# Dilated attention of an encoder layer: distance matmuls of two dilations against a VectorE multiplication by exponential tables

## What was changed

The distance matmuls stay for dilation 16 alone. For dilations 4 and 1 ScalarE writes tables exp(-slope x distance) for all heads once, at the start; they lie in DRAM and are loaded for a pair of heads into one of two buffers. In a step of these dilations the exponential is taken of the bare scores, and VectorE multiplies the result in place by the table (`mask`). All jobs of a step get one width, so one activation covers both heads; the step buffers are twice as large. TensorE issues scores two steps ahead of the values. The end of a unit is parted anew: VectorE copies numerators out of PSUM in four pieces of 64 partitions, ScalarE takes logarithms straight from PSUM, and one VectorE multiplication covers both heads. The diff is cut: of functions that are written anew, removed lines stand only in `qk` and in the order of VectorE's work, since the kernel above has them, and waits of other stages, whose counts alone change, are left out.

```diff
+        steps.append((2, 128, [(2 * half + i, 0, 0)]))
+    for a in (2 * half, 2 * half + 1):
+        steps.append((1, 48, [((a, 0), 0, 16), ((a, 3), 80, 0)]))
+        steps.append((1, 64, [((a, 1), 16, 0), ((a, 2), 48, 0)]))
     for i in range(4):
         jobs = []
         for j in range(4 * i, 4 * i + 4):
+            lo = min(max(0, 8 * j - 4), 112)
+            jobs.append((j, lo, lo - (8 * j - 8)))
+        steps.append((0, 16, jobs))
     return steps
+def masked(un, t):
+    return 8 * un + t - 1
...
+        Eh = [at(f"Eh{i}", 7776 + 2560 * i, [128, 1280], BF16) for i in range(2)]
-        PT = [at(f"PT{i}", R0 + 24576 + 1024 * i, [128, 512], BF16) for i in range(4)]
-        o_sb = [at(f"o_sb{i}", R0 + 32768 + 4096 * i, [128, 1024], F32) for i in range(2)]
+        PT = [at(f"PT{i}", R0 + 24576 + 2048 * i, [128, 1024], BF16) for i in range(4)]
+        o_sb = at("o_sb", R0 + 36864, [128, 1024], F32)
...
             def qk(b, hp, hf, t):
...
+                q.wait_ge(T.a_exp, G - 1)
...
-                for hh in range(2):
-                    bank = 4 + 2 * (G % 2) + hh
-                    slope = cI[:, 2 * p - (2 * hp + hh) + 7, :]
-                    if p == 2:
-                        i = mm(pp[:, bank, :], slope, Ab[:, 0:128].unsqueeze(1).broadcast_to([128, 4, 128]), False, True)
-                    for (key, lo, hi, col) in jobs:
-                        if p == 1:
-                            z = lo - (32 * key[1] - 16)
-                            i = mm(pp[:, bank, col:col + 4 * (hi - lo)], slope, Ab4[:, :, z:z + hi - lo], False, True)
-                        elif p == 0:
-                            z = lo - (8 * key - 4)
-                            i = mm(pp[:, bank, col:col + 8 * (hi - lo)], slope,
-                                   Ab1[:, 8 * hf:8 * hf + 8, z:z + hi - lo], False, True)
-                    i.then_inc(T.p_qk, 1)
+                                i = mm(pp[:, bank, c * 8 * n:(c + 1) * 8 * n],
+                                       K1c[rows, key, :, :].rearrange("p s u -> p (s u)"),
+                                       QKTs[rows, hp, 8 * hf:8 * hf + 8, lo:lo + n], c == 0, c == 3)
+                if p == 2:
+                    for hh in range(2):
+                        i = mm(pp[:, 4 + 2 * (G % 2) + hh, :], cI[:, 7 - (2 * hp + hh), :],
+                               Ab[:].unsqueeze(1).broadcast_to([128, 4, 128]), False, True)
+                i.then_inc(T.p_qk, 1)
...
             def pv(b, hp, hf, t):
...
+                if p == 2:
+                    q.wait_ge(T.a_exp, G + 1)
+                    q.wait_ge(T.g_ones, 3 * (b + 1))
+                    if hp > 0:
+                        q.wait_ge(T.d_V16, 64 * (b * 3 + hp))
+                else:
+                    q.wait_ge(T.v_em, masked(un, t))
+                    q.wait_ge((T.d_V1, T.d_V4)[p][sl], 16 * (2 * b + hp // 2 + 1))
+                P = PT[G % 4]
                 for hh in range(2):
                     if p == 2:
+                        q.wait_ge(T.v_ev, 4 * (un - 1) + 2 * t + hh + 1)
+                        q.wait_ge(T.a_nrm, 5 * (un - 1) + 2 * t + hh + 1)
...
                 qk(b, *units[0])
+                qk(b, *units[1])
                 for n in range(80):
-                    if n + 1 < 80:
-                        qk(b, *units[n + 1])
+                    if n + 2 < 80:
+                        qk(b, *units[n + 2])
                     pv(b, *units[n])
...
+            for h in range(8):
+                hp, hh = h // 2, h % 2
+                e.activation(out=Est[:, hp, 256 * hh:256 * hh + 256], in_=distf[:, 128:384], func=AF.Exp,
+                             scale=-(2.0 ** (1 - h))).then_inc(T.a_E, 1)
+                e.activation(out=Est[:, hp, 512:1280].rearrange("p (f h x) -> p f h x", f=2, h=2)[:, :, hh, :],
+                             in_=distf[:, 384:768].rearrange("p (f x) -> p f x", f=2), func=AF.Exp,
+                             scale=-(2.0 ** (-1 - h))).then_inc(T.a_E, 1)
...
+            def exp(un, t):
+                G = un * 10 + t
+                p, n, jobs = STEPS[un % 2][t]
+                q.wait_ge(T.p_qk, G + 1)
+                q.wait_ge(T.p_pv, G - 3)
+                bank = 4 + 2 * (G % 2)
+                if p == 2:
+                    e.activation(out=PT[G % 4][:].rearrange("p (h x) -> p h x", h=2), in_=pp[:, bank:bank + 2, :],
                                  func=AF.Exp).then_inc(T.a_exp, 1)
                 else:
+                    m = len(jobs)
+                    x = 8 * n if p == 0 else 4 * n
+                    e.activation(out=PT[G % 4][:, 0:m * 2 * x].rearrange("p (c h x) -> p h c x", c=m, h=2),
+                                 in_=pp[:, bank:bank + 2, 0:m * x].rearrange("p h (c x) -> p h c x", c=m),
+                                 func=AF.Exp).then_inc(T.a_exp, 1)
+            def logs(un):
+                q.wait_ge(T.p_pv, 10 * (un + 1))
+                q.wait_ge(T.v_y, un)
+                for a in range(2):
+                    cs = slice(512 * a, 512 * a + 512)
+                    e.activation(out=lz[0:64, cs], in_=pp[64:128, a, :], func=AF.Ln).then_inc(T.a_nrm, 1)
+                    e.activation(out=lz[64:128, cs], in_=pp[0:64, 2 + a, :], func=AF.Ln).then_inc(T.a_nrm, 1)
+            def inverse(un):
+                q.wait_ge(T.a_nrm, 5 * un + 4)
+                e.activation(out=lz[:], in_=lz[:], func=AF.Exp, scale=-1.0).then_inc(T.a_nrm, 1)
...
+                        exp(b * 8 + un, t)
+                        if t == 1 and un > 0:
+                            logs(b * 8 + un - 1)
+                        if t == 3 and un > 0:
+                            inverse(b * 8 + un - 1)
+                logs(b * 8 + 7)
                 q.wait_ge(T.g_toep, 8)
                 ut(b, 0)
+                inverse(b * 8 + 7)
                 ut(b, 1)
...
+            def mask(un, t):
+                G = un * 10 + t
+                b, hp, hf = un // 8, un % 8 // 2, un % 2
+                p, n, jobs = STEPS[hf][t]
+                E = Eh[hp % 2]
+                q.wait_ge(T.a_exp, G + 1)
+                q.wait_ge(T.d_E[hp % 2], 16 * (2 * b + hp // 2 + 1))
+                P = PT[G % 4]
+                if p == 1:
+                    Ew = E[:, 0:512].rearrange("p (y u) -> p y u", u=64)
+                    Pw = P[:, 0:16 * n].rearrange("p (c y u) -> p c y u", c=2, u=n)
+                    runs = ((0, 1), (1, 2)) if n == 48 else ((0, 2),)
+                else:
+                    Ew = E[:, 512 + 384 * hf:896 + 384 * hf].rearrange("p (y u) -> p y u", u=24)
+                    Pw = P[:].rearrange("p (c y u) -> p c y u", c=4, u=16)
+                    runs = {6: ((0, 1), (1, 4)), 9: ((0, 3), (3, 4))}.get(t, ((0, 4),))
+                for c0, c1 in runs:
+                    z = jobs[c0][2]
+                    if c1 - c0 == 1:
+                        i = e.tensor_tensor(out=Pw[:, c0], in0=Pw[:, c0], in1=Ew[:, :, z:z + n], op=ALU.mult)
+                    elif p == 1:
+                        Pf = P[:].rearrange("p (c x) -> p c x", c=2)
+                        i = e.tensor_tensor(out=Pf, in0=Pf, in1=E[:, 0:512].unsqueeze(1).broadcast_to([128, 2, 512]),
+                                            op=ALU.mult)
+                    else:
+                        i = e.tensor_tensor(out=Pw[:, c0:c1], in0=Pw[:, c0:c1],
+                                            in1=Ew[:, :, z:z + n].unsqueeze(1).broadcast_to([128, c1 - c0, 16, n]),
+                                            op=ALU.mult)
+                i.then_inc(T.v_em, 1)
             def evacuate(un):
+                q.wait_ge(T.p_pv, 10 * (un + 1))
+                q.wait_ge(T.v_y, un)
+                for a in range(2):
+                    cs = slice(512 * a, 512 * a + 512)
+                    e.tensor_copy(out=o_sb[0:64, cs], in_=pp[0:64, a, :]).then_inc(T.v_ev, 1)
+                    e.tensor_copy(out=o_sb[64:128, cs], in_=pp[64:128, 2 + a, :]).then_inc(T.v_ev, 1)
             def attended(un):
                 hp, hf = un % 8 // 2, un % 2
+                q.wait_ge(T.a_nrm, 5 * un + 5)
+                q.wait_ge(T.v_ev, 4 * un + 4)
+                e.tensor_tensor(out=QKT[:, hp, hf * 1024:(hf + 1) * 1024], in0=o_sb[:], in1=lz[:],
+                                op=ALU.mult).then_inc(T.v_y, 1)
...
-                    if un % 2 == 1 and hp < 3:
-                        fill4(b, hp + 1)
+                    for t in range(2, 10):
+                        mask(un, t)
+                        if t == 4 and un % 8 > 0:
+                            attended(un - 1)
+                        if t == 8 and un % 2 == 1 and hp < 3:
+                            fill4(b, hp + 1)
                     evacuate(un)
                     if un % 2 == 1 and hp < 3:
                         fill1(b, hp + 1)
-                    if un < b * 8 + 7:
-                        attended(un)
...
+            def load_E(b, hp):
+                if hp >= 2:
```

(125 more changed lines are left out.)

50 lines of the change are left out of this document (19 added, 31 removed).

## The computation

```python
def _dilated_band_attention(q, k, v, slopes, window, dilation):
    ...
    s = jnp.einsum('bnqrhe,bnkrhe->bnrhqk', qb, kw)
    rel = jnp.arange(3 * blk)[None, :] - blk - jnp.arange(blk)[:, None]
    ...
    bias = -slopes[:, None, None] * (dilation * jnp.abs(rel)).astype(jnp.float32)[None]
    s = jnp.where(valid[None, :, :, None], s + bias[None, None, None], NEG_INF)
    lse = jax.nn.logsumexp(s, axis=-1)
    p = jnp.exp(s - lse[..., None])
    o = jnp.einsum('bnrhqk,bnkrhe->bnqrhe', p, vw).reshape(B, s_pad, H, E)[:, :S]
    ...

def _dilated_attention(q, k, v, g_q, g_k):
    ...
    results = [_dilated_band_attention(q, k, v, slopes, w, d) for (w, d) in DILATED_PATTERNS]
    lses = jnp.stack([r[1] for r in results], axis=0)
    wts = jax.nn.softmax(lses, axis=0)
    o = sum(wts[i][..., None] * results[i][0] for i in range(len(results)))
    return o.reshape(B, S, D_ATT)
```

## Baseline

| what | value |
|---|---|
| time, median of 3 runs | 3589.74 us (3570.72 to 3960.08) |
| span of the profiled execution, slowest core | 3572.2 us |
| spans of the eight cores | 3542.1 to 3572.2 us |
| granted TensorE clock, median of each die | 0.974 and 0.972 |
| busy, whole span | TensorE 3278.7, ScalarE 1368.5, VectorE 1180.6, GpSimd 1152.5 us |
| busy from 1485 to 1612 us, nearly all of the last attention | TensorE 114.20, ScalarE 109.69, VectorE 31.92, GpSimd 0.17 us of 127 |
| granted clock in that window | 0.96 |
| chain of waits that ended last | TensorE 74%, DMA 6%, issue 5%, GpSimd 5%, ScalarE 4%, VectorE 4% |

### Profiler output for the unedited kernel

The page is one execution under the profiler, slowest core; times in us unless marked ns, Lnnn a source line. Parts: engine busy times, 40 slices in busy tenths (PEclk is TensorE's granted clock), DMA queues, the critical chain, the costliest instruction groups (busy, mean ns, idle before and its releaser), DMA issues.

```text
span 3572.2 us, 71287 instructions; the slowest of 8 cores (3542.1 to 3572.2 us)
## 1 busy us (share of the span) xinstructions
PE 3278.7 (92%) x26848; PEld 2184.9 (61%) x26848; DVE 1180.6 (33%) x1936; ACT 1368.5 (38%) x2578; POOL 1152.5 (32%) x884
## 2 busy tenths in 40 slices
PE   2898789898898789988999999999999999999998
PEld 1345544464445544454677777777777777777776
DVE  1343465326542464326322222222222222222221
ACT  1336744495437744585222222222222222222221
POOL 3565267405670167404122221212122221212121
PEclk7999999999999999999999999999999999999999
DMA  9655265525544275547511111111121111211110
GB/s 171 124 117 116 77 219 123 111 55 200 150 108 105 76 222 121 110 113 254 160 54 42 54 50 58 54 36 54 36 72 42 54 49 41 72 37 54 37 54 30
DMA packets 268673, 331.56 MB, mean 93 GB/s; under 512 B 168384, under 2 KB 214464, under 8 KB 266416
## 3 DMA queue, kind: packets, MB, share of 16 engines
q1 hardware_dynamic: 248352, 288.19, 28.4%
q0 software_dynamic: 19984, 38.80, 7.2%
HBM read 254.76 MB, written 112.03 MB: 103 GB/s over the span
## 4 chain that ended last, share of the span: by engine, by line
PE 74%; DMA 6%; issue 5%; POOL 5%; ACT 4%; DVE 4%; SPq 1%; DVEq 0%; ACTq 0%; POOLq 0%
PE pp L290 73%; DMA s_xt<-x 4%; POOL s_small L1001 2%; ACT s_PT L590 1%; DMA s_wa<-w_ada 1%; DVE s_small L773 1%; DVE s_o_sb L825 1%; ACT s_sqq L570 1%; ACT s_lz L611 1%; SPq L1237 1%; POOL s_zt L1060 1%; DVE s_qkb L797 1%; POOL s_zt L1062 0%; DVE pp L862 0%; PE pp L330 0%
## 5 line engine op out<-in xcount | busy, mean ns | idle before, releaser
L717 ACT ACTIVATE s_sgB<-pp 128x256 f32<-128x256 f32 x704 | 269.9, 384 | 1271.0 <-PE pp L290 1187.1
L290 PE MATMUL pp<-s_h2T,s_wg 128*128 128x256 bf16 x5632 | 732.4, 273 | 3.9 <-DMA s_h2T<-s_hbB 3.9
L290 PE MATMUL pp<-s_h2T,s_wu 128*128 128x256 bf16 x5632 | 731.7, 273 | 0.0
L290 PE MATMUL pp<-s_wd,s_actT 128*128 128x512 bf16 x2816 | 722.2, 379 | 3.6 <-DVE s_actT L944 3.6
L944 DVE TENSOR_TENSOR s_actT<-pp,s_sgB 128x256 bf16<-128x256 f32 x704 | 295.9, 424 | 1262.0 <-ACT s_sgB L717 1201.6
L290 PEld LDWEIGHTS pp<-s_h2T,s_wg 128*128 128x128 bf16 x5632 | 552.0, 98 | 218.5 <-issue 4.4
L290 PE MATMUL pp<-s_w_in_sb,s_hT 128*128 128x512 bf16 x2560 | 580.7, 384 | 55.1 <-DVE s_qkb L797 33.6
L290 PEld LDWEIGHTS pp<-s_h2T,s_wu 128*128 128x128 bf16 x5632 | 552.0, 98 | 64.7
L290 PEld LDWEIGHTS pp<-s_w_in_sb,s_hT 128*128 128x128 bf16 x2560 | 247.1, 99 | 361.7 <-issue 91.1
L290 PEld LDWEIGHTS pp<-s_wd,s_actT 128*128 128x128 bf16 x2816 | 275.5, 98 | 186.8 <-issue 4.1
L1069 POOL TENSOR_TENSOR s_hbB<-s_t1B,s_modm 128x1024 bf16<-128x1024 f32 x64 | 150.4, 2350 | 720.9 <-DVE s_t1B L877 720.9
(11 more groups left out here) (104 smaller groups left out, 3113.4 us busy)
## 6 DMA issues: line engine op xcount, KB each, us to landing
s_xt<-x SPq DMA_DIRECT2D x128, 512.0 KB, 6.1
x1s<-s_xt SPq DMA_DIRECT2D x64, 512.0 KB, 4.3
s_x1b<-x1s SPq DMA_DIRECT2D x32, 1024.0 KB, 5.9
out<-s_ot SPq DMA_DIRECT2D x64, 512.0 KB, 3.0
vscr<-s_v_sb SPq DMA_DIRECT2D x128, 192.0 KB
s_V<-vscr SPq DMA_DIRECT2D x32, 768.0 KB, 8.0
s_wa<-w_ada POOLq DMA_DIRECT2D x12, 1024.0 KB, 33.1
s_V<-vscr SPq DMA_DIRECT2D x48, 192.0 KB, 4.1
```

Source lines behind the costliest of these rows:

```text
L290: return e.matmul(o, lhsT=l, rhs=r, start=st, stop=sp, skip_group_check=True)
L717: e.activation(out=sgB[J % 2][:], in_=pp[:, 4 + J % 4, 0:256], func=AF.Silu).then_inc(T.a_gu, 1)
```

## Timing with the edit

The kernel needs nearly the same time, 0.43% more.

The changed kernel takes 3607.93 us (median of 18 runs) beside 3588.97 us before (18 runs). The ratio is 1.0043, with a 95% interval of 1.0023 to 1.0064: slower by some 15 us.

A forecast was written before the change was run, and what follows sets the result against it. Before, ScalarE and TensorE waited in turn for each other; after, ScalarE was to set the pace. A unit falling from 16.0 to 14.2 us gains 1.8 x 32 = 58 us: 3532 us predicted, range 3480 to 3590.

The forecast's parts named there:

- The price of a unit before, 16.0 us: In the last attention, before the change: four units from 1533.48 to 1597.44, so 16.0 us each; 32 units are 512 us.
- The term of the sum: Gain of each unit (pair of heads, half of the queries, ten steps): 1.8 us, times 32 units, 58 us.
- The price of a unit after, 14.2 us: Unit after the change, ScalarE setting the pace: 13.4 us of its work plus some 0.8 of waiting, 14.2 us.
- The price of the multiplication, 0.6 us: VectorE's added multiplication between exponential and value matmul: 0.6 us for 1024 elements, 5 us a unit.
- that VectorE has room for it: VectorE's work in a unit, with the added multiplication, makes 10 us and fits; two steps of lead hide most latency.
- The way to a slower kernel that was named: Multiplication at 1.22 us makes a unit 16.8 us, the kernel 26 us slower, 3615 us; chance of slower 0.08.

## Review

### Why the prediction was wrong

**The main cause of the slower time, a stage that was not in the sum.** The forecast, 58 us faster, took the gain of one unit (a pair of heads, half of the queries) in the last attention times 32, as if all units were alike. The measured kernel is 0.43% slower, some 15 us, because the first attention is not like the last: GpSimd expands the convolution's tables in it, in multiplications of some 2.04 us, and each holds up VectorE's multiplication of two operands in SBUF, which takes 1.48 us there in the mean where it takes 0.69 alone. That attention went from 141.1 to 158.6 us. With GpSimd's multiplications replaced by fills with zeros it took 132.0 us, and the kernel 0.9971 of the time before. In the kernel before, the same replacement shortened the first attention by only 8.7 us: what GpSimd held up there were the products with the inverse, two in a unit, and the copies of keys. The Trainium skill, page "SBUF — State Buffer", section "Who interferes with whom", says that a VectorE instruction with two SBUF inputs contends with a GpSimd instruction that reads SBUF and not with one that only writes it, and that the later one is blocked for the whole of the other. The traces agree: begun just behind a GpSimd multiplication, a VectorE one of 256 elements took 2.00 us in place of 0.28, and beside the fill one of 1024 took 0.69 as it does alone.

The profile before showed it. The product with the inverse took 2873 ns at most where 1222 was its median, four copies of keys took 4.29 us in the first attention while GpSimd worked and 0.90 after it had ended, and the first attention was 8 us longer than the others (durations as least, median and most, then two entries of the timeline):

```profile
L833 DVE TENSOR_TENSOR s_QKT<-s_o_sb,s_lz x64: 1216/1222/2873, 305.7 to 1618.1; 64x1024 bf16<-64x1024 f32 x64
...
309.83 4.29 DVE L811 COPY s_K4c<-s_QKT 128x512 bf16<-128x512 bf16 x4
...
378.16 0.90 DVE L811 COPY s_K4c<-s_QKT 128x512 bf16<-128x512 bf16 x4
```

GpSimd explains why the time got longer, and not why the gain is missing. Without its multiplications in either kernel the four attentions are 7.5 us shorter with the change and the whole 2.7, not 58. The steps below say where the rest went.

**The price of a unit before, 16.0 us, was too high.** It was the mean of four units, one of which took 18.0 us at a clock of 0.91 while weights came in at 287 GB/s. An ordinary unit took 15.3 to 15.4 us. The term of the sum was 1.8 us a unit and should have been 1.1: 35 us in place of 58.

**The price of a unit after, 14.2 us, was right at full clock only, and by luck.** It was 14.25 us in the one unit that had the full clock throughout. The forecast had added up 13.4 us of work for ScalarE and 0.8 of waiting; ScalarE was busy for 12.6 us of such a unit and idle for 1.7, so two errors cancelled. And taking away matmuls lowered the granted clock in the attentions from about 0.96 to between 0.72 and 0.84, by stretches at the lower of TensorE's two levels, 1.2 GHz; the mean unit was 14.77 us. That gave back 0.5 us of the 1.1 a unit. That the clock follows TensorE's work is shown: with matmuls that add zero in the same places it was 1.00 in all 144 units, and the spread of their times was gone. It can't be bought back that way: with two zero-adding matmuls of 256 columns in each step a unit took 14.69 us and the kernel 1.0057 of the time before, with two of 384 or 512 it took 15.12. These units also show that ScalarE alone does not set the pace after the change, as the forecast had it: more work on TensorE made each unit longer at an unchanged clock.

**The price of the multiplication, 0.6 us, and that VectorE has room for it, held.** 1024 elements take 0.69 us and VectorE is busy 9 to 11 us of a unit, where GpSimd is idle. The Trainium skill, page "VectorE: DVE Perf Modes", section "The perf-mode tier table", gives bf16 `tensor_tensor` in SBUF twice the rate of fp32. The trace agrees roughly: 0.69 us for 1024 bf16 elements and 1.22 for the product of 1024 f32 elements, a factor of 1.8. The way to a slower kernel that was named, a multiplication of 1.22 us everywhere, came about only in the first attention (1.48 us), and by way of GpSimd.

**Left out: the start and end of each attention, and the setup.** The first exponential table is loaded behind the values. VectorE idles 7.7 us for it at each of four starts, but loaded early it gave only 2.2 to 2.7 us each, so most of that idle time lay beside other waits of the start. (TensorE's clock is low there as well, 0.50 from 1511 to 1526 us in the last attention, where before it was 0.70 from 1484 to 1496; no run shows what that costs.) The end of an attention, from the last exponential to the last product with the inverse, takes 10.0 us in sequences 2 to 4 where it took 8.8. The setup and first projection took 3.3 us more; the tables' 16 activations are new there, but no run has them alone.

Together, for one of the three attentions that GpSimd leaves alone, in us: the first exponential starts 0.5 later, the first unit takes 1.1 more, the six in the middle 0.7 less each, the last 0.8 less, and the end 1.2 more. That is 2.2 less, where the forecast of 1.8 a unit has 14.4 less. For the whole, in the mean of the cores: the first attention +17.5, the three others -6.5, the setup +3.3, the stretches between and the end of the kernel -1.8, so +12.5 beside the +15 of the ratio.

### What to carry to other kernels

A gain per step times the number of steps holds only if every stage has the same neighbours: look at each stage's row for an engine that is busy in one and idle in the others, above all GpSimd beside a VectorE operation with two SBUF inputs. Take the price of a step from steps at full clock, several of them, and not from a mean over a stretch. When matmuls are taken away without the step getting much shorter, TensorE's clock can fall, as it did here from 0.96 to some 0.81 in the attentions, and the remaining matmuls are then to be reckoned at the lower one.

### What was not expected of the hardware

GpSimd lost little by the contention. Its multiplications took 1.94 us at least, 1.97 in the median and 2.40 at most beside VectorE's new work, and its busy time in the first attention was 54.27 us before and 53.73 after; VectorE was busy there for 108.4 us for the work of 81.3. So nearly all of the wait fell on VectorE. In the kernel before, single GpSimd multiplications were held up for longer, 2.93 us at most.

A fill by GpSimd left VectorE's two-operand multiplications as they were (0.69 us for 1024 elements), but not its copies of one operand within SBUF (357 ns in the mean in place of 286). Copies out of PSUM were untouched by either: 683 ns beside GpSimd's multiplications, 683 after them.

A DMA's issue on the sync engine, 0.39 us in the median, took 4.1 to 5.9 us on the slowest core right behind the value loads at the start of an attention.
